# Two ada units ahead of three half-depth qkv units, in the front of a two-layer decoder trunk

### Which function is being tuned?

```python
def reference(x, c, positions, ...):            # x 1x256x1024, c 1x1024
    mods = jnp.einsum('bd,ldm->lbm', jax.nn.silu(c), ada_w) + ada_b[:, None, :]   # ada_w 2x1024x6144
    for i in range(DEPTH):                      # two layers
        shift_m, scale_m, gate_m, shift_f, scale_f, gate_f = jnp.split(mods[i][:, None, :], 6, axis=-1)
        u = x * (1.0 + scale_m) + shift_m
        y = moba_mixer(u, ...) if i == 0 else hgrn2_mixer(u, ...)
        x = layer_norm(ALPHA * x + (1.0 + gate_m) * y, ln_g[i, 0], ln_b[i, 0])
        u = x * (1.0 + scale_f) + shift_f
        y = swiglu(u, ...) if i == 0 else moe_swiglu(u, ...)    # 2816 wide; 8 experts of 3584, top 2
        x = layer_norm(ALPHA * x + (1.0 + gate_f) * y, ln_g[i, 1], ln_b[i, 1])
    return x

def moba_mixer(u, positions, w_in, w_out):      # 8 heads of 128, causal softmax over 256 positions
    q, k, v = jnp.split(u @ w_in, 3, axis=-1)
    q, k = partial_rotary(heads(q), positions), partial_rotary(heads(k), positions)
    return merge(moba_attention(q, k, heads(v))) @ w_out
```

### What does the change do?

The stream's start becomes an explicit list, FRONT: ada 0 and 2 (shift and scale of the first 512 columns) come first, then the first halves of qkv 0, 1 and 2 alternate with ada 1 and 3, then the second halves of qkv 0, 1 and 2. qkv 0 and 1 are accumulated in the four Y banks, qkv 2 in the pair banks; the second half of x's columns is transposed through the TURN bank. x is loaded in two pieces, a tile of 128 rows each, further back in the queue. All ada sums stay on VectorE; ada 4 to 7 are laid out explicitly between weight parts, ada 8 comes before the attention loop and ada 9 after it. ScalarE and VectorE call `splits.upto`, which makes the parts up to a given one. The GpSimd multiplication that makes x whole for stage 1 waits for later events, and two splits of the output weights of layer 0 and layer 1 move. The diff leaves out declarations of semaphores, the counting of pair banks and the index of ada sums (by ADA_ORDER).

```diff
@@ -68,9 +68,7 @@
 
 def plan_stream():
 
-    s = [("ada", j) for j in range(4)]
-    s += [("qkv", 0), ("qkv", 1), ("ada", 4), ("qkv", 2), ("ada", 5), ("qkv", 3), ("ada", 6),
-          ("qkv", 4), ("ada", 7), ("qkv", 5), ("ada", 8), ("ada", 9), ("wo", 0), ("wo", 1)]
+    s = []
     for g in range(len(FGROUPS)):
         ada = [("ada", a) for a in ADA_IN_FFN[g]]
         if g == 0:
@@ -91,7 +89,17 @@
 
 
 
-RAW = [(u, h) for u in plan_stream() for h in range(parts_of(u))]
+FRONT = [(("ada", 0), 0), (("ada", 0), 1), (("ada", 2), 0), (("ada", 2), 1),
+         (("qkv", 0), 0), (("ada", 1), 0), (("qkv", 1), 0), (("ada", 1), 1),
+         (("qkv", 2), 0), (("ada", 3), 0), (("ada", 3), 1), (("qkv", 0), 1), (("qkv", 1), 1), (("qkv", 2), 1),
+         (("ada", 4), 0), (("qkv", 3), 0), (("ada", 4), 1), (("qkv", 3), 1),
+         (("ada", 5), 0), (("qkv", 4), 0), (("ada", 5), 1), (("qkv", 4), 1),
+         (("ada", 6), 0), (("qkv", 5), 0), (("ada", 6), 1), (("qkv", 5), 1),
+         (("ada", 7), 0), (("ada", 7), 1), (("wo", 0), 0), (("ada", 8), 0), (("ada", 8), 1),
+         (("wo", 0), 1), (("wo", 1), 0), (("wo", 1), 1), (("ada", 9), 0), (("ada", 9), 1)]
+X_BEHIND = {(("ada", 2), 1): 0, (("qkv", 0), 0): 1}
+ADA_ORDER = [0, 2, 1, 3] + list(range(4, DEPTH * ADA_UNITS))
+RAW = FRONT + [(u, h) for u in plan_stream() for h in range(parts_of(u))]
 for h in range(2):
     for i in range(2):
         RAW.insert(RAW.index((("rec", 2 + i), h)), (("ada", ADA_LATE - 2 + i), h))
...
@@ -419,7 +431,9 @@
             if h == 0 and parts_of((kind, a)) == 2:
                 return firsts_used, FIRSTS[m]
             if kind == "qkv":
-                first = {4: PAIR_AT["v0"], 5: PAIR_AT["v1"]}.get(a, PAIR_AT["qk"] + NT * a)
+                if a < 2:
+                    return qk_full, NT * (a + 1)
+                first = {4: PAIR_AT["v0"], 5: PAIR_AT["v1"]}.get(a, PAIR_AT["qk"] + NT * (a - 2))
                 return pair_full, first + NT
             if kind == "rec":
                 return pair_full, rec_at(REC_ITEMS.index((a, NT - 1))) + 1
...
@@ -510,8 +527,9 @@
                 src, n = raw_source(unit, h)
                 dst = raw[:, i % SLOTS, 0:n].rearrange("p (k n) -> p k n", k=src.shape[1])
                 sp.dma_start(dst, src).then_inc(raw_filled[i % SLOTS], 16)
-                if i == 1:
-                    sp.dma_start(x_t[:], x[0].rearrange("(t p) d -> p t d", p=P)).then_inc(x_loaded, 16)
+                if (unit, h) in X_BEHIND:
+                    t = X_BEHIND[unit, h]
+                    sp.dma_start(x_t[:, t, :], x[0, t * P:(t + 1) * P, :]).then_inc(x_loaded[t], 16)
 
             def expert_weights(p):
                 for e in repeats(sp, p, NE):
@@ -593,7 +611,7 @@
                     pool.tensor_tensor(out[:, t, :], out[:, t, :], rows[1], ALU.add).then_inc(x_whole, 1)
 
             whole_x(0, x_t, early_rows, [(gate_full, NT)] * NT)
-            whole_x(1, x_t, early_rows, [(zturn_full, zturn(2, NT - 1, 1))] * NT)
+            whole_x(1, x_t, early_rows, [(l_lo_ready, 12), (recturn_read, 7)])
             pool.wait_ge(gcum_ready, 1)
             pool.iota(iota[:], pattern=[[1, 2 * CAP]], base=0, channel_multiplier=0,
                       allow_small_or_imprecise_dtypes=True).then_inc(iota_ready, 1)
@@ -699,37 +717,59 @@
                 act.activation(stat[:, t, 14:15], stat[:, t, 13:14], ACT.Sqrt).then_inc(std_ready, 1)
 
 
-            splits.ahead(("qkv", 0), 0)
+            def modulate_x(t, half):
+
+                if half == 0:
+                    b, read = pair_take(), pair_free
+                else:
+                    act.wait_ge(xturn_full, t + 1)
+                    b, read = TURN_B, xturn_read
+                ks, ts = slice(4 * half, 4 * half + 4), slice(t * P, (t + 1) * P)
+                for j in range(4):
+                    k = 4 * half + j
+                    ins = act.activation(big_a[:, k, ts], b[:, j * P:(j + 1) * P], ACT.Identity,
+                                         scale=modc[:, 0, KD + k:KD + k + 1], bias=modc[:, 0, k:k + 1])
+                ins.then_inc(read, 1)
+                act.wait_ge(read, t + 1)
+                act.activation(l_hi[:, ks, ts], big_a[:, ks, ts], ACT.Copy).then_inc(l_hi_ready, 1)
+
+            splits.upto(SPLIT_AT[("qkv", 0), 0])
+            act.wait_ge(ada_cols_read, 2)
+            for t in range(NT):
+                modulate_x(t, 0)
+            splits.upto(SPLIT_AT[("qkv", 1), 1])
             act.wait_ge(ada_cols_read, 4)
             for t in range(NT):
-                for half in range(2):
-                    split_left(t, half, lambda k: dict(func=ACT.Identity, scale=modc[:, 0, KD + k:KD + k + 1],
-                                                       bias=modc[:, 0, k:k + 1]))
-            splits.ahead(("qkv", 0), 2)
+                modulate_x(t, 1)
+            splits.upto(SPLIT_AT[("qkv", 2), 1])
 
             act.wait_ge(angles_ready, 1)
             act.activation(ang[:, 2:4], ang[:, 2:4], ACT.Sin).then_inc(sincos_ready, 1)
 
             act.wait_ge(lb_logits_ready, 1)
             act.activation(lbc[:, 3:5, :], lbc[:, 0:2, :], ACT.Exp).then_inc(lb_exp_ready, 1)
-            for u in range(4):
+            for u in range(2):
+                splits.ahead(("qkv", u), 2)
+                for t in range(NT):
+                    act.wait_ge(qk_full, NT * u + t + 1)
+                    act.activation(tok[:, t, u * W:(u + 1) * W], Y_B[2 * u + t][:], ACT.Copy).then_inc(qk_read, 1)
+            for u in range(2, 4):
                 splits.ahead(("qkv", u), 2)
                 for t in range(NT):
                     empty(tok[:, t, u * W:(u + 1) * W])
             splits.ahead(("qkv", 4), 2)
             for t in range(NT):
                 empty(tok[:, t, 4 * W:5 * W])
-            splits.ahead(("qkv", 4))
             for j in range(4):
                 empty(q_f[:, 2 * j:2 * j + 2, :].rearrange("p k s -> p (k s)"))
 
-            splits.ahead(("qkv", 5), 2)
             for t in range(NT):
                 empty(tok[:, t, 5 * W:6 * W])
-            splits.ahead(("qkv", 5))
+            splits.upto(SPLIT_AT[("wo", 0), 0])
             for j in range(4):
                 empty(k_f[:, 2 * j:2 * j + 2, :].rearrange("p k s -> p (k s)"))
             take_gate_row()
+            splits.upto(SPLIT_AT[("wo", 0), 1])
 
             for i in range(NH + 3):
                 if i >= 3:
@@ -755,8 +795,8 @@
 
                         act.wait_ge(head_full, h - 1)
                     act.activation(probs_f[:, h % 2, :], TURN_B[:, 0:3 * P], ACT.Copy).then_inc(turn_free, 1)
+            splits.ahead(("wo", 1), 0)
             load_ln_rows(0, 0)
-            splits.ahead(("wo", 1), 0)
             sqrt_table()
             splits.ahead(("wo", 1), 1)
             deviation(0, 0)
...
@@ -1159,25 +1205,39 @@
             pe.transpose(SMALL_B[:, KD:3 * KD], lb_rows, ident[0:2 * KD, 0:2 * KD])
             pe.transpose(SMALL_B[:, 2 * P:2 * P + 4 * DEPTH * KD], ln_rows_in, ident[0:4 * DEPTH * KD, 0:4 * DEPTH * KD])
             pe.transpose(SMALL_B[:, 3 * KD:4 * KD], nw_rows, ident[0:KD, 0:KD]).then_inc(rows_turned, 1)
-            pe.wait_ge(x_loaded, 16)
-
-            turn_x([0])
-
             pe.wait_ge(c_ready, 1)
             pe.wait_ge(rows_read, 1)
-            for a in range(4):
-                add_partitions(a)
-            turn_x([1])
+            add_partitions(0)
+            turn_x(0)
+            add_partitions(2)
+            turn_x(1)
+            turn_rest_of_x(0)
 
 
             def project_qkv(u):
                 for t in range(NT):
                     product(claim(), ("qkv", u), t).then_inc(pair_full, 1)
 
-            for u in range(5):
-                project_qkv(u)
-                if u >= 1:
-                    add_partitions(3 + u)
+            for u in range(2):
+                for t in range(NT):
+                    half_product(Y_B[2 * u + t], ("qkv", u), t, 0)
+            add_partitions(1)
+            k_banks = []
+            for t in range(NT):
+                k_banks.append(claim())
+                half_product(k_banks[t], ("qkv", 2), t, 0)
+                if t == 0:
+                    add_partitions(3)
+            turn_rest_of_x(1)
+            for u in range(2):
+                for t in range(NT):
+                    half_product(Y_B[2 * u + t], ("qkv", u), t, 1).then_inc(qk_full, 1)
+            for t in range(NT):
+                half_product(k_banks[t], ("qkv", 2), t, 1).then_inc(pair_full, 1)
+            project_qkv(3)
+            add_partitions(4)
+            project_qkv(4)
+            add_partitions(5)
             pe.wait_ge(rotated, NT)
 
             def turn_heads(first_column):
@@ -1188,9 +1248,9 @@
 
             turn_heads(0)
             project_qkv(5)
-            add_partitions(8)
+            add_partitions(6)
             turn_heads(D)
-            add_partitions(9)
+            add_partitions(7)
             gate_row_product(0)
 
```

(107 more changed lines are left out.)

### Where does the old version spend its time?

The page is one execution under the profiler, slowest core; times in us unless marked ns, Lnnn a source line. Parts: engine busy times, 40 slices in busy tenths (PEclk is TensorE's granted clock), DMA queues, the critical chain, the costliest instruction groups (busy, mean ns, idle before and its releaser), DMA issues.

```text
span 1602.5 us, 17550 instructions
## 1 busy us (share of the span) xinstructions
PE 1499.9 (94%) x7059; PEld 1237.7 (77%) x7060; DVE 1328.7 (83%) x1206; ACT 991.7 (62%) x893; POOL 46.0 (3%) x46
## 2 busy tenths in 40 slices
PE   2897999998999789999999999999999999999995
PEld 2675778887777667888888888888888888888884
DVE  6885698776887779889888898888888888988997
ACT  2544443344474437777777777777777777777772
POOL 0000030000200003000000000000000000000000
PEclk9998999999999979999999999999999999999998
DMA  9882678884556338999999999999999999999991
GB/s 344 308 320 84 206 233 320 305 287 163 190 191 229 110 133 324 357 363 382 375 352 352 363 352 349 372 344 362 365 345 361 359 356 354 355 364 349 365 361 45
DMA packets 163163, 482.65 MB, mean 301 GB/s; under 512 B 8844, under 2 KB 10988, under 8 KB 163076
## 3 DMA queue, kind: packets, MB, share of 16 engines
q1 hardware_dynamic: 160612, 477.23, 81.5%
q10 hardware_dynamic: 2464, 4.23, 0.8%
HBM read 480.38 MB, written 1.05 MB: 300 GB/s over the span
## 4 chain that ended last, share of the span: by engine, by line
PE 55%; DVE 6%; issue 1%; ACT 1%; DVEq 0%; ACTq 0%
PE bank L1044 17%; PE bank L1046 17%; PE bank L1045 17%; DVE w_lo L1654 4%; PE bank L1117 1%; ACT w_hi L622 1%; PE bank L1441 1%; PE bank L1447 0%; DVE tok L2233 0%; PE bank L1448 0%; DVE hf_lo L1922 0%; DVE stat L1765 0%; DVE y_t L1758 0%; DVE y_t L1745 0%; DVE arena L2171 0%
## 5 line engine op out<-in xcount | busy, mean ns | idle before, releaser
L1654 DVE TENSOR_TENSOR w_lo<-raw,w_hi 128x2048 fp32r<-128x2048 f32 x405 | 929.9, 2324 | 109.9 <-ACT w_hi L622 87.3
L622 ACT ACTIVATE w_hi<-raw 128x2048 fp32r<-128x2048 f32 x336 | 639.6, 1918 | 164.8 <-PE bank L1046 164.8
L1044 PE MATMUL bank<-w_hi,l_hi 128*128 128x512 f32 (+1 forms) x1376 | 547.4, 398 | 31.4 <-DVE l_lo L1711 12.0
L1046 PE MATMUL bank<-w_hi,l_lo 128*128 128x512 f32 (+1 forms) x1376 | 538.2, 391 | 0.0
L1045 PE MATMUL bank<-w_lo,l_hi 128*128 128x512 f32 (+1 forms) x1376 | 537.6, 391 | 0.0
L1044 PEld LDWEIGHTS bank<-w_hi,l_hi 128*128 128x128 f32 x1376 | 261.7, 190 | 88.4 <-issue 26.9
L1046 PEld LDWEIGHTS bank<-w_hi,l_lo 128*128 128x128 f32 x1376 | 261.5, 190 | 55.4
L1045 PEld LDWEIGHTS bank<-w_lo,l_hi 128*128 128x128 f32 x1376 | 262.1, 191 | 51.5 <-issue 0.2
L1044 PE MATMUL bank<-w_hi,hf_hi 128*128 128x512 f32 x528 | 207.9, 394 | 3.7 <-DVE hf_lo L1922 3.0
L1046 PE MATMUL bank<-w_hi,hf_lo 128*128 128x512 f32 x528 | 205.9, 390 | 0.0
L1045 PE MATMUL bank<-w_lo,hf_hi 128*128 128x512 f32 x528 | 205.6, 389 | 0.0
(11 more groups left out here) (256 smaller groups left out, 799.4 us busy)
## 6 DMA issues: line engine op xcount, KB each, us to landing
raw<-in_moe_w_gate SPq DMA_DIRECT2D x112, 1024.0 KB, 7.4
raw<-in_moe_w_up SPq DMA_DIRECT2D x112, 1024.0 KB, 7.2
raw<-in_moe_w_down SPq DMA_DIRECT2D x112, 1024.0 KB, 7.3
raw<-in_ada_w SPq DMA_DIRECT2D x48, 1024.0 KB, 6.6
raw<-in_rec_w_in SPq DMA_DIRECT2D x16, 1024.0 KB, 5.5
raw<-in_attn_w_in SPq DMA_DIRECT2D x12, 1024.0 KB, 7.7
raw<-in_ffn_w_gate SPq DMA_DIRECT2D x11, 1024.0 KB, 5.2
raw<-in_ffn_w_up SPq DMA_DIRECT2D x11, 1024.0 KB, 5.6
```

The lines of the kernel that those rows point to most:

```text
L622: act.activation(w_hi[:, m % SPLITS, :], raw[:, raw_i % SLOTS, :], ACT.Copy).then_inc(hi_ready, 1)
L1044: pe.matmul(dst, hi, w_hi_k, start=start, stop=False)
L1046: return pe.matmul(dst, lo, w_hi_k, start=False, stop=stop)
L1654: dve.tensor_tensor(w_lo[:, m % SPLITS, 0:n], raw[:, raw_i % SLOTS, 0:n], w_hi[:, m % SPLITS, 0:n].bitcast(F32), ALU.subtract).then_inc(ra ...
```

### How fast was the old version?

| | |
|---|---|
| time, median of 3 runs (lowest to highest) | 1606.08 us (1597.51 to 1607.53) |
| the profiled execution: its time, its span | 1604.49 us, 1602.5 us |
| busy TensorE matmul / weight load | 1499.9 us / 1237.7 us |
| busy VectorE / ScalarE / GpSimd | 1328.7 us / 991.7 us / 46.0 us |
| mean granted TensorE clock | 0.979 |
| first 60 us: TensorE busy, VectorE busy | 24.0 us, 40.1 us |
| DMA, mean over the span | 301 GB/s |

### What was predicted before the run?

TensorE was taken to bound most of the kernel, VectorE the front through its list up to the rotation. 20 us earlier heads - 2 for ada 9 + 1 for layer 1 splits = 19 us, giving 1587 us, range 1580 to 1598.

### Did it help?

The edit saved 1.6% of the run time.

The changed kernel took 1577.72 us (median of 4 runs, 1573.89 to 1580.4) against 1604.42 us before (4 runs, 1597.51 to 1607.53). The ratio is 0.9844, 95% interval 0.981 to 0.9877: 26.7 us or 1.6% faster. Measured again later it was 1578.46 us, ratio 0.9841 (0.9823 to 0.9858).

A forecast was written before the change was run, and what follows sets the result against it.

The forecast's parts named there:

- the first matmul at 27 us: Front: with only ada 0 and 2 summed before the first product, TensorE starts some 21 us earlier than 48.49 us.
- 88 us was forecast: Turning of the heads before attention: begins near 88 us instead of 108.06 us, 20 us earlier.
- the forecast had 18: Front without layer 1: heads turned 20 us earlier, less 2 us charged for ada 9 after attention.
- VectorE's list up to the rotation: Front: 12 ada halves and 10 low parts instead of 16 and 11, about 60 us instead of 74, decide the cost.
- forecast 83: Rotation before attention: near 83 us instead of 101.81 us, from 14.6 us less VectorE work and most waits gone.
- 20 us at the heads: Turning of the heads: 20 us earlier through VectorE's shorter list, kept to the end.
- Ada 9 behind attention: After attention: another 6 us of VectorE, charged 2 us because VectorE had idled 6.92 us there for TensorE.
- splits moved in layer 1 may return 1 us: Layer 1: moving the weight splits may gain 1 us.

### Why the prediction missed its range

The measured 1577.72 us lies 2.3 us below the lower end of 1580 us, and 9.3 us below the forecast of 1587 us; as a gain it is 26.7 us against 19. The direction and the chances pointed right; one term of the sum was far too small. Below, "at equal clock" means the difference between two kernels in a fit of 44 runs with one level for each kernel and one slope, 1.14 us less for each 0.001 more of the run's mean granted TensorE clock. A "lead" is by how much the same matmul starts earlier than in the trace of the kernel before.

**The main cause of the gain: the front works earlier.** The forecast put the first matmul at 27 us, by counting sums of 3.1 us on VectorE; it came at 25.73 us instead of 48.49 us. TensorE was then busy 61.9 of the 64 us up to the turning of the heads, at 90.31 us instead of 108.06 us, where 88 us was forecast. With the front changed and layer 1 left as it was, the kernel took 1586.25 us against 1601.6 us before, 15.4 us less, 16.3 us at equal clock; the forecast had 18. Taking the earlier start back alone, with all four first ada units summed ahead of the first product, cost 6.6 to 7.4 us (9.8 us at equal clock). So this term was sound in size. (A small misreading in it did no harm: VectorE's wait of 1.81 us for data stood before the second ada unit, not the third. With x further back in the queue it is gone, and the four halves ended at 20.6 us, where 21 us was forecast.)

**Its reason was wrong.** The forecast said that VectorE's list up to the rotation decides, 60 us of work instead of 74. It doesn't: an equal list with a first product 14.1 us later lost 8.3 us at attention, and a rotation moved back by 10.8 us lost only 3.5 us at the turning of the heads and 4.1 to 4.8 us in the whole time. TensorE's matmuls bind from the first product on, and the rotation (78.63 us, forecast 83) had 7 us to spare. The trace of before showed it too: from 48 to 108 us TensorE was busy 59.51 of 60 us, and the rotation ended at 106.2 us, 1.9 us ahead of the turning of the heads. The shorter list matters in that it keeps the rotation out of the way, which it would not have done with four more sums of 3.1 us. That a sum over the wrong chain gave 20 us at the heads, where 17.8 us was measured, is luck.

**Ada 9 behind attention cost next to nothing.** Two us were charged. VectorE had idled 6.92 us there for TensorE; now it reaches the first gating with no idle time, at 151.10 us, 0.3 us after TensorE ended the product for it at 150.8 us, and TensorE waits 0.56 us for ada 9's last sum. This is read from the trace; no run moved ada 9 alone. The gating comes 22 us earlier (173.05 us before), although attention began only 19.2 us earlier (114.98 us instead of 134.15 us). Some of those 2.8 us are clock: between the two the granted clock was 0.87 before and 1.00 after.

**The term that failed: "splits moved in layer 1 may return 1 us", and nothing at all for GpSimd's x.** Alone on the kernel before, the two edits of layer 1 brought 13.1 us (10.9 to 16.4), 5.9 us at equal clock, and 10.5 us of lead in the trace; on top of the new front they brought 7.8 to 8.5 us, 6.6 us at equal clock. The larger surprise is GpSimd's, which the forecast does not mention. Its four multiplications and additions of x had run just as VectorE took three sums and two left halves (the low parts of the activations) for TensorE. Beside them the three sums lasted 4.49 us instead of 2.32 us, and the stretch to the next copy 9.95 us instead of 5.91 us. The lead grew by 4.6 us in the same place in each kernel with the edit, and by nothing in the one without; that edit alone was worth 7.7 us between medians and 3.2 us at equal clock. It could have been read before: in that trace three sums at 409.08 us last 4.47 us, and 2.33 us at every other place, with GpSimd busy from 410.61 to 421.3 us.

```profile
409.08 4.47 DVE L1674 SCALAR_TENSOR_TENSOR acc<-raw,ccol,acc 128x512 f32<-128x512 f32 x3
410.61 2.39 POOL L591 TENSOR_TENSOR x_t<-x_t,tok 128x1024 f32<-128x1024 f32 x1 [186.61 <-PE bank L1117]
```

The move of the splits of the recurrence's output weights, 6.7 us of VectorE that had stood directly behind the recurrence and ahead of the last gatings, is worth 5.8 us in the traces and 3.4 us at equal clock, but only 0.1 to 0.9 us between the medians. The granted clock from 500 to 620 us was 0.90 in the three traces without the move and 0.93 or 0.94 in the five with it, so a part of the 5.8 us may reach the time through the clock.

**What no term held: the clock.** At equal clock the changed kernel gains 22.8 us; the measured 26.7 us hold some 4 us of a clock that happened to be, or was made, higher. That is more than the 2.3 us by which the range was missed, so the miss of the range itself leans on the clock; the layer 1 term was too small by about 5 us at the least either way. From 120 to 200 us the four windows of 20 us show 0.83, 0.85, 0.89 and 0.91 before and 1.00 in each after; from 500 to 620 us they show 0.90 and 0.93. The difference in the second place stands in every trace with the move of the splits. That in the first doesn't belong to the front alone: the kernel with the old front and both edits of layer 1 had 0.83 from 120 to 140 us and 1.00 from there to 200 us. How much of the whole the change causes is not settled by 8 runs, in which the clock went from 0.981 to 0.988.

### What carries over to other kernels?

When sums on one engine stand in front of products on another, split both by the depth of the contraction: half of the sums is enough for half of each product, and the rest of the sums hides under matmuls. Then ask which of the two chains binds after the change, by moving one of them alone, as a good total can rest on the wrong one. Look at what runs beside each instruction of an engine that is almost always idle: 10.6 us of GpSimd work stretched VectorE's on the critical path by 4 us, and it was enough to run half of it a few us later and the rest some 38 us later.

### What did the runs show of the hardware?

- A run's mean granted clock carries most of the scatter between runs of one kernel: among 16 runs of the kernel before, those at 0.987 took 1594.74 and 1597.55 us and those at 0.979 took 1604.37 and 1604.49 us. Differences of 3 us between kernels are read better at equal clock or from the lead in the traces than from four-run medians. Both have a limit: equal clock takes out what an edit gains through the clock, and a lead holds the clock of its one execution.
- The first matmuls after the long idle start follow each other 0.43 us apart (25.73, then 27.18 and 28.46 us for every third one), and from about 32 us on 0.23 us apart. That is close to the ratio of the two levels, 1.2 and 2.4 GHz, though the window from 20 to 40 us shows a granted clock of 1.00. Where the record does show the lower level, in the kernel before from 416.4 to 420 us (0.56), they are 0.43 us apart as well. Before the first product TensorE had been busy 6.86 of 18 us.
- A VectorE instruction that reads two tensors in SBUF stands beside a GpSimd one: a sum of 0.75 us took 2.91 us and left halves of 0.69 us took 5.61 us for two, while a copy out of PSUM kept its 0.68 us.
- GpSimd's own operations are slower in places too, and there both lose: an addition of 128x1024 takes 2.40 us where VectorE is idle and 4.32 us at 189.06 us of the changed kernel, and the low parts around it take 4.50 us for one and 8.27 us for the next two, where one elsewhere takes 2.29 us. All four x operations of that place meet low parts so, before and after the change; no run moved them.
